# Second mixer of a two-block network: small stages placed between projections, attention heads in pairs, transposes as products with a diagonal of inverse sums

**Profiler page.** The page is one execution under the profiler, slowest core; times in us unless marked ns, Lnnn a source line. Parts: engine busy times, 40 slices in busy tenths (PEclk is TensorE's granted clock), DMA queues, the critical chain, the costliest instruction groups (busy, mean ns, idle before and its releaser), DMA issues.

```text
span 2859.0 us, 29410 instructions
## 1 busy us (share of the span) xinstructions
PE 2633.1 (92%) x12358; PEld 1936.5 (68%) x12358; DVE 1232.5 (43%) x1725; ACT 844.2 (30%) x1176; POOL 443.4 (16%) x353
## 2 busy tenths in 40 slices
PE   8999999999999999999999999999978668877774
PEld 6888887658888888888876578888864337532221
DVE  4333346525544345434375245534333664431114
ACT  4222332354322243222322543222232432210011
POOL 3201230003211232112200032202110002000001
PEclk9999999999999999999999999999989779989996
DMA  4233252102432323332322012333221000469992
GB/s 156 89 103 103 74 203 74 45 1 90 160 118 103 110 96 152 129 117 96 111 89 74 1 59 109 151 109 122 99 89 41 30 0 3 164 244 422 422 411 104
DMA packets 56217, 348.31 MB, mean 122 GB/s; under 512 B 6258, under 2 KB 6258, under 8 KB 19602
## 3 DMA queue, kind: packets, MB, share of 16 engines
q1 hardware_dynamic: 48690, 317.59, 29.6%
q0 software_dynamic: 4944, 20.40, 2.0%
q10 hardware_dynamic: 2448, 8.39, 0.7%
HBM read 329.59 MB, written 16.78 MB: 121 GB/s over the span
## 4 chain that ended last, share of the span: by engine, by line
PE 86%; DVE 5%; DMA 3%; ACT 2%; issue 2%; POOL 1%; POOLq 0%; SPq 0%; DVEq 0%; ACTq 0%
PE psum L201 86%; DMA expert_ring<-moe_in 1%; PE psum L204 1%; DMA expert_ring<-moe_down 1%; ACT mixer_arena L220 1%; DVE x L231 1%; DVE mixer_arena L228 1%; DVE mixer_arena L223 1%; ACT mixer_arena L219 1%; POOL square_sum L223 1%; DVE square_sum L231 1%; DVE mixer_arena L231 0%; DVE small L240 0%; DVE w_lo L223 0%; ACT h_hi L220 0%
## 5 line engine op out<-in xcount | busy, mean ns | idle before, releaser
L201 PE MATMUL psum<-h_hi,w_hi 128*128 128x512 f32 x1904 | 751.9, 395 | 11.2 <-ACT h_hi L220 9.5
L201 PE MATMUL psum<-h_lo,w_hi 128*128 128x512 f32 x1904 | 744.5, 391 | 2.0 <-POOL h_lo L223 1.1
L201 PE MATMUL psum<-h_hi,w_lo 128*128 128x512 f32 x1904 | 743.8, 391 | 0.0
L223 DVE TENSOR_TENSOR w_lo<-ring,w_hi 128x1024 fp32r<-128x1024 f32 x358 | 459.5, 1293 | 659.5 <-ACT w_hi L220 659.0
L220 ACT ACTIVATE w_hi<-ring 128x1024 fp32r<-128x1024 f32 x358 | 370.6, 1039 | 777.4 <-PE psum L201 732.2
L201 PEld LDWEIGHTS psum<-h_hi,w_hi 128*128 128x128 f32 x1904 | 359.2, 189 | 92.7 <-issue 15.7
L201 PEld LDWEIGHTS psum<-h_lo,w_hi 128*128 128x128 f32 x1904 | 359.2, 189 | 82.7 <-issue 4.2
L201 PEld LDWEIGHTS psum<-h_hi,w_lo 128*128 128x128 f32 x1904 | 358.9, 188 | 74.8
L201 PE MATMUL psum<-hidden_hi,w_hi 128*128 128x512 f32 x704 | 273.9, 389 | 0.0
L201 PE MATMUL psum<-hidden_lo,w_hi 128*128 128x512 f32 x704 | 273.9, 389 | 0.0
L201 PE MATMUL psum<-hidden_hi,w_lo 128*128 128x512 f32 x704 | 273.9, 389 | 0.0
(11 more groups left out here) (197 smaller groups left out, 2118.0 us busy)
## 6 DMA issues: line engine op xcount, KB each, us to landing
ring<-ffn_in SPq DMA_DIRECT2D x88, 1024.0 KB, 5.4
expert_ring<-moe_in SPq DMA_DIRECT2D x64, 1024.0 KB, 23.9
ring<-ffn_out SPq DMA_DIRECT2D x32, 1024.0 KB, 4.9
expert_ring<-moe_down SPq DMA_DIRECT2D x32, 1024.0 KB, 25.5
ring<-w_mod SPq DMA_DIRECT2D x24, 1024.0 KB, 4.9
ring<-mix_w_in SPq DMA_DIRECT2D x20, 1024.0 KB, 4.9
ring<-ffn_out SPq DMA_DIRECT2D x16, 512.0 KB, 4.3
ring<-mix_w_out SPq DMA_DIRECT2D x8, 1024.0 KB, 5.0
```

The source lines that it names most:

```text
L201: return self.e.matmul(out, lhsT, rhs, start=start, stop=stop, skip_group_check=loose) if self.e else UNBUILT
L223: return self.e.tensor_tensor(out, a, b, op) if self.e else UNBUILT
```

**Timings so far.**

- time, median of 3 runs: 2862.86 us (2861.29 to 2865.99)
- the profiled execution: 2860.88 us, span 2859.0 us
- TensorE matmul: 2633.1 us busy (92%)
- VectorE: 1232.5 us (43%)
- ScalarE: 844.2 us (30%)
- GpSimd: 443.4 us (16%)
- mean granted TensorE clock: 0.959

**Task.**

```python
def hybrid_mixer_2(h, ...):
    c_q, c_kv, k_rope, gq, gk, gv, gz, ga, gb, p = split_sizes(h @ w_in, IN_SIZES)   # 256,128,32,4x256,4,4,256
    y_mla = mla_attention(c_q, c_kv, k_rope, ...)   # 8 heads
    y_gdn = gdn_mixer(gq, gk, gv, gz, ga, gb, ...)  # 4 heads
    y_pool = pool_mixer(p, pool_w, pool_scale)
    return jnp.concatenate([y_mla, y_gdn, y_pool], axis=-1) @ w_out
def mla_attention(...):
    q = rms_norm_2(c_q, q_norm_g) @ w_uq      # per head 64 plain + 32 rotary
    kv = rms_norm_2(c_kv, kv_norm_g) @ w_ukv  # per head 64 key + 64 value
    # rotary on q's 32 and on the shared k_rope; s = q.k * scale, block-causal in chunks of 64
    p = softmax(s); out = p @ v
def gdn_mixer(...):
    qkv = silu(causal_depthwise_conv(concat(q, k, v), conv_w))   # 4 taps, 6 tiles of 128 channels
    q, k = l2_norm(q), l2_norm(k)
    g = -exp(a_log) * softplus(a + dt_bias); beta = sigmoid(b)
    o = gated_delta_rule(q, k, v, g, beta)
    return rms_norm_2(o, out_g) * silu(z)
# pool_mixer: trailing-window means (2, 4, 8, 16) minus the token, a 64x64 map, a scale
```

**Modification.** The projections are loaded and done in the order ckv, cq, gk, gq, gv, p, z, with the small stages between them on every engine. The first goes tile by tile over both halves. The columns of w_uq are ordered so that two heads give one product of 128 plain rows and one of 128 rows with the rotary parts, and odd heads keep their rotary rows (32 of zeros and 32) below the plain ones. Probabilities are no longer scaled: VectorE writes a diagonal of the inverse sums, and the transposes are products with that diagonal. Two heads are mixed into one bank with one epilogue. The gate rows and decay products use one bank (7) in place of several, in halves. The silu of z moves from the delta-rule stage to the end of the projections.

```diff
     def mixer2_tensor(e):
-        product(... "cq"); product(... "ckv")
...
-        for g in range(3):
-            product(e, KD, *h, PROJ2_BANKS[2 + g], ("g", g),
...
-        product(... "z"); product(... "p")
...
+        project("ckv", True)
+        project("cq")
...
+        project("gk")
...
+        for pr in range(MLA_HEADS // 2):
+            claim(e, K_BANKS[pr], uk_copied.at(("k", pr)), uk_copied_v.at(("k", pr)))
+            for i in range(2):
+                m = e.matmul(psum[rows_of(i), K_BANKS[pr], :], w[:, 2 * pr + i, 0:NOPE], tile2(CKV), True, True)
+            m.then_inc(*uk_product.inc(("k", pr)))
+        project("gq")
...
+        project("gv")
+        for pr in range(2):
+            query_tensor(e, pr)
+        for pr in range(2):
+            rope_tensor(e, ("q", pr), Q_BANKS[pr][0], tile2(Q_TEMP[pr % 2][0]))
+        project("p")
...
+        project("z")
+        for n in (2, 3, 0, 1):
+            claim(e, UNIT_BANKS[n], logged.at(("unit", n)))
+            e.wait_ge(*latent_square.at(("unit", n)))
+            e.matmul(psum[:, UNIT_BANKS[n], :], K("sum64"), tile2(UNIT_TILE[n]), True, True).then_inc(*gdn_sum.inc(n))
...
     def mixer2_vector(e):
...
+        gdn_conv_vector(e, 0)
+        gdn_conv_vector(e, 1)
+        split_lo(e, 2)
+        for pr in range(2):
+            rope_vector(e, pr)
+        gdn_conv_vector(e, 4)
+        gdn_conv_vector(e, 5)
+        split_lo(e, 2)
...
+        for pr in range(2, 4):
+            rope_vector(e, pr)
+        pool_levels_vector(e, 0)
+        pool_levels_vector(e, 1)
+        split_lo(e, 2)
+        for n in (2, 3, 0, 1):
+            e.wait_ge(*rooted.at(("unit", n)))
+            e.scalar_tensor_tensor(qkv_T(n), qkv_T(n), HEAD ** -0.5 if n < 2 else 1.0, tile2(UNIT_TILE[n]), ALU.mult,
+                                   ALU.mult).then_inc(*gdn_unit.inc(n))
...
     def mla_divide_vector(e, hd):
...
-            e.tensor_scalar(p, p, rs[:, at:at + 1], None, ALU.mult).then_inc(*mla_divided.inc((hd, t)))
+        e.tensor_tensor(diagonal(hd).rearrange("p (t n) -> p t n", t=NT), K("ident").unsqueeze(1).to_broadcast([P, NT, P]),
+                        rs[:, cs].unsqueeze(2).to_broadcast([P, NT, P]), ALU.mult).then_inc(*mla_divided.inc(hd))
...
+    def mla_turn_tensor(e, hd):
...
+                m = e.matmul(psum[:, FLIP_BANKS[bi], c:c + P], p[:, a0 + kt * P:a0 + (kt + 1) * P], dg[:, t * P:(t + 1) * P],
+                             True, True)
...
+    def mla_mix_tensor(e, pr):
...
+        for kt in range(NT):
+            off, n = SB_PART[kt][0], T - kt * P
+            e.wait_ge(*(uv_copied_a if kt % 2 else uv_copied).at(kt))
+            for hd in (2 * pr, 2 * pr + 1):
+                m = e.matmul(psum[rows_of(hd), MIX_BANK, kt * P:T], tile2(V_NAT + kt)[:, hd * HEAD:(hd + 1) * HEAD],
+                             flip(hd)[:, off:off + n], kt == 0, kt == NT - 1)
+        m.then_inc(*mla_mixed.inc(pr))
```

More of the change, by code:

```diff
@@ L327, in weight_loads @@
         yield from ffn_loads(io["ffn2_in"][layer], io["ffn2_out"][layer], io["w_mod"], 2 * layer * MOD_STEPS)
-    for j in range(7):
+    for j in (1, 0, 3):
         yield "split", io["w_in2"][j], SLOT
     yield "w_ukv", io["w_ukv"], MLA_HEADS * P
-    yield "w_uq", io["w_uq"], 2 * MLA_HEADS * QK
+    for j in (2, 4):
+        yield "split", io["w_in2"][j], SLOT
+    yield "w_uq", io["w_uq"], io["w_uq"].shape[1]
+    for j in (6, 5):
+        yield "split", io["w_in2"][j], SLOT
     for j in range(D // CW):
@@ L462, in three, with product @@
         return e.matmul(out, l_lo, r_hi, False, final)
-    def product(e, kt_n, hi, lo, hi_ready, lo_ready, banks, key, until):
+    def product(e, kt_n, hi, lo, hi_ready, lo_ready, banks, key, until, by_tile=False):
         k0 = 0
@@ L470, in product @@
             kn, b = SUBS[s][2] // CW, s % NSUB
[L471 to L481, removed]
+            for n, k in [(n, k) for k in range(kn) for n in range(2)] if by_tile else [(n, k) for n in range(2) for k in range(kn)]:
+                c = slice(k * CW + n * P, k * CW + n * P + P)
+                if k0 + k == 0:
+                    claim(e, banks[n], *until(n))
+                m = three(e, psum[:, banks[n], :], w_hi[:, b, c], w_lo[:, b, c], hi(k0 + k), lo(k0 + k),
+                          k0 + k == 0, k0 + k == kt_n - 1, (w_hi_ready.at(s), *hi_ready(k0 + k)),
+                          (w_lo_ready.at(s), *lo_ready(k0 + k)))
+                if k == kn - 1:
+                    done = [(key, n)] * (k0 + kn == kt_n) + [("sub", s)] * n
+                    if done:
+                        m.then_inc(*products.inc(*done))
             k0 += kn
@@ L1401, in mixer2_tensor @@
         m.then_inc(*ab_turned.inc(0))
-        for g in range(3):
-            product(e, KD, *h, PROJ2_BANKS[2 + g], ("g", g),
[L1404 to L1409, removed]
+        claim(e, 1, gate_vector.at("bias"))
@@ L1424, in mixer2_tensor @@
[L1424 to L1428, removed]
+        w = slot_of(RAW["w_ukv"])[:, 0:MLA_HEADS * P].rearrange("p (h c) -> p h c", c=P)
+        for pr in range(MLA_HEADS // 2):
[3 more added lines that the diff above has]
+            m.then_inc(*uk_product.inc(("k", pr)))
@@ new lines, in mixer2_tensor @@
+        project("gq")
+        for t in range(NT):
+            claim(e, V_BANKS2[t], (uv_copied_a if t % 2 else uv_copied).at(t))
+            e.matmul(psum[:, V_BANKS2[t], :], tile2(CKV)[:, t * P:(t + 1) * P], w[:, :, NOPE:P], True, True).then_inc(
+                *uk_product.inc(("v", t)))
+        claim(e, 7, gate_scalar.at("kd"))
+        e.wait_ge(*gate_vector.at("g"))
+        e.matmul(psum[:, 7, 0:16], K2("incl"), g_c, True, True)
+        e.matmul(psum[:, 7, 16:32], K2("later"), g_c, True, True).then_inc(*gate_product.inc("sums"))
@@ new lines, in mixer2_tensor @@
+        for hd in range(2):
+            mla_scores_tensor(e, hd)
+        for hd in range(MLA_HEADS):
+            mla_turn_tensor(e, hd)
+            if hd in (1, 6):
+                pool_tensor(e, 0 if hd == 1 else 1)
+            elif hd in (0, 2):
+                gate_rows_tensor(e, ("beta", "decay")[hd // 2], 0)
+            elif hd == 3:
+                decay_tensor(e, 0)
+            elif hd in (4, 5):
+                decay_scores_tensor(e, "aq"[hd - 4], 0)
+            if hd + 2 < MLA_HEADS:
+                mla_scores_tensor(e, hd + 2)
+            if hd in (0, 2):
+                gate_rows_tensor(e, ("beta", "decay")[hd // 2], 1)
+            elif hd == 3:
+                decay_tensor(e, 1)
+            elif hd in (4, 5):
+                decay_scores_tensor(e, "aq"[hd - 4], 1)
+            if hd % 2:
+                mla_mix_tensor(e, hd // 2)
@@ L1441, in mixer2_tensor @@
[L1441 to L1487, removed]
@@ L1549, in decay_scores_tensor @@
-    def decay_scores_tensor(e, key):
-        for par in range(2):
-            claim(e, 3 + par, decay_vector.at((key, par)))
+    def mla_turn_tensor(e, hd):
+        p, dg = prob(hd), diagonal(hd)
+        for bi in range(3):
+            claim(e, FLIP_BANKS[bi], (flipped_v if bi == 0 else flipped_a).at((hd, bi)))
+        e.wait_ge(*mla_divided.at(hd))
+        for t in range(NT):
+            a0 = sum((u + 1) * P for u in range(t))
+            for kt in range(t + 1):
+                _, bi, c = SB_PART[kt]
+                c += (t - kt) * P
+                m = e.matmul(psum[:, FLIP_BANKS[bi], c:c + P], p[:, a0 + kt * P:a0 + (kt + 1) * P], dg[:, t * P:(t + 1) * P],
+                             True, True)
+        m.then_inc(*mla_turned.inc(hd))
@@ L1627, in mixer2_vector @@
                 *gate_vector.inc(*["dt"] * (t == NT - 1)))
+        e.wait_ge(*rooted.at("ckv"))
+        e.scalar_tensor_tensor(tile2(CKV), tile2(CKV), W("kv_norm", 0, 1), tile2(39), ALU.mult, ALU.mult).then_inc(
+            *latent_normed.inc("ckv"))
+        split_lo(e, 2)
+        for pr in range(MLA_HEADS // 2):
+            e.wait_ge(*uk_product.at(("k", pr)))
+            e.tensor_copy(tile2(KF + 2 * pr + 1)[HIGH, :], psum[HIGH, K_BANKS[pr], :]).then_inc(*uk_copied_v.inc(("k", pr)))
+        split_lo(e, 1)
@@ new lines, in mixer2_vector @@
+        e.wait_ge(*tables_loaded.at("second"))
+        e.wait_ge(*rope_swapped.at("kr"))
+        e.tensor_tensor(kr_sine, psum[:, 6, :], K2("sin32"), ALU.mult).then_inc(*roped.inc(("kr", "turned")))
+        e.tensor_tensor(kr_turned, kr, K2("cos32"), ALU.mult).then_inc(*roped.inc())
+        e.wait_ge(*roped.now())
+        e.tensor_tensor(kr_turned, kr_turned, kr_sine, ALU.add).then_inc(*roped.inc("kr"))
+        e.wait_ge(*rooted.at("cq"))
+        for n in range(2):
+            e.scalar_tensor_tensor(tile2(CQ + n), tile2(CQ + n), W("q_norm", n, n + 1), tile2(40), ALU.mult,
+                                   ALU.mult).then_inc(*latent_normed.inc(*["cq"] * n))
@@ new lines, in mixer2_vector @@
+        gate_steps_vector(e)
+        gdn_conv_vector(e, 2)
+        split_lo(e, 1)
+        gdn_conv_vector(e, 3)
+        for t in (0, 2):
```

(136 more changed lines are left out.)

516 lines of the change are left out of this document (207 added, 309 removed).

**Predicted.** TensorE was taken to bound the kernel up to the projections' end; behind them neither TensorE nor VectorE is full, each waiting for the other. 2862.9 - 12 (small stages) - 47 (attention) gives 2804 us, range 2774 to 2830.

**Outcome.** The kernel now needs 2.5% less time.

The changed kernel takes 2793.22 us (median of 4, 2789.36 to 2795.2), the kernel before 2864.43 us beside it: a ratio of 0.9754, 95% interval 0.9741 to 0.9767, 71.2 us less. The profiled execution took 2789.36 us, its span is 2787.5 us, 71.5 us under that of before.

What follows compares the result with a forecast made beforehand.

Steps and rivals of the forecast that it cites:

- Small stages: Latent norms, keys, values, queries, rotary products and gates behind the projections: 54 us becomes 45, about 3 at the start, 12 saved.
- going tile by tile at the start: At the start of the projections, by-tile order gives back about 3 us.
- stalls under the projections: Under the projections, long VectorE pieces (convolution, pooling) stand ahead of weight splits: 8 us charged.
- Attention: In the attention loop, VectorE falls from 85 to 45 to 50 us; 133 us becomes 86, 47 saved.
- filling: In the attention loop, 10 us counted on top of the time of 8 heads.
- 9.5 us per head: In the attention loop, the chain of scores, maximum, exponentials and banks free again is the limit, about 9.5 us.
- VectorE loses some 10 us by the diagonals: In the attention loop, VectorE's four scalings per head, about 16 us in all, go, against 5.5 for the diagonals.
- Two heads in one bank: In the attention loop, VectorE loses half of the half-width epilogues; no separate size given.
- Work under the projections: VectorE and ScalarE work goes under the projections, charged only 8 us of stalls.
- Nothing behind the loop changes: Behind the attention loop, which ends as before with the last mixing product, no time is gained or lost.
- The other side: VectorE pieces starve the weight ring, unit norms hold the first head, heads keep their pace: 2875 us; slower had chance 0.03.

**Why the prediction was right, and where its steps missed.**

The forecast was 2804 us, range 2774 to 2830, faster; 2793.2 us was measured. The direction and the bulk held: before the change TensorE sat idle for over a third of the attention loop (47.6 of 128.3 us), most of it behind VectorE's queue, and many of the small stages behind the projections ran one engine at a time. The sum of its terms was 59 us; 71.2 were measured.

The cause, outright: TensorE waits less, and for a smaller part its own work is shorter. From the first projection product to the last mixing product the changed kernel is 64.8 us shorter (270.4 to 205.6); 41.2 us of that are idle time of TensorE (66.9 to 25.7) and 23.6 us busy time (203.5 to 179.8). In the loop the granted clock was 0.74 before and is 0.88 now; how many of the 23.6 us the clock gave, how many the fewer products, and whether the clock rose by the shorter waits, no run separates.

The gain comes in three steps of about equal size. With the convolutions, silu, unit norms and window sums only moved from the attention loop to a place just ahead of it, the kernel took 2863.5 us, as before (2863.7 us): the loop was 30.3 us shorter and the part ahead 32.5 us longer. Against that kernel, the changed kernel with all projections kept in front took 2815.2 us, 48.3 less. Of these, 23.7 us are in the part ahead of the first maximum of scores (176.8 to 153.1 us): 3.4 us under the projections, of which the first goes tile by tile, and 20.5 us behind them, by the rewritten small stages together with the side work beside them (10.7 us less work of TensorE and 9.8 us less idle time). 22.6 us are in the loop (95.8 to 73.2 us). The last 22.0 us (2815.2 to 2793.2) are the order, with the small stages between the projections.

- *Small stages, 12 us forecast.* This term was mis-sized. First projection to first scores fell from 142.1 to 120.1 us, 22.0 us. TensorE's work was sized about right: its busy time there fell by 8.4 us (122.7 to 114.3), where 6.5 were forecast for the small stages (39.5 to 33) and about 3 more for going tile by tile at the start, which gave 3.4. The waits were not. The 54 us that I took for the small stages began at 2178 us, where the window was cut; the last projection product of before starts at 2173.9, so they took 59 us, and 3 of the 5 us cut off were waiting. What was left of the waits was charged at 12 us, 8 for stalls under the projections and 4 for the unit norms; TensorE was idle for 5.8 us, 5.2 of them in one wait on a copy of values behind two convolutions. The first scores did not wait for the unit norms, the first maximum did.
- *Attention, 133 to 86 us forecast, 47 saved.* The size held: first scores to the last mixing product is 128.3 us before and 85.4 after, 42.9 saved. The make-up did not. I had 10 us of filling and 9.5 us per head, set by the chain of scores, maximum and exponentials. The filling is 17.3 us, most of it one wait of 15.0 us while VectorE finishes pooling, two splits and the unit norms. The rest is 68.1 us with TensorE busy for 63.2: the heads go at TensorE's pace, 8.5 us each. The two errors cancel, so that the size held is in part luck. VectorE was busy for 54.4 us of the 85.4, not for 45 to 50: 11.9 us of pooling, splits and unit norms fell behind the first scores.
- *VectorE loses some 10 us by the diagonals.* In the old loop the scalings took 16.2 us, as forecast, but in the changed kernel with scalings put back they take 12.2 us against 5.5 for the diagonals, and VectorE's busy time in the loop differs by only 3.7 us (46.2 to 42.5). No time comes of it: with scaling and transposes put back the changed kernel took 2794.4 us, 1.2 more. I left out that a head's products with the diagonal cost TensorE 2.50 us against 1.31 us for transposes. In the old kernel, where VectorE holds TensorE up, the diagonals alone gave 4.4 us, with a granted clock over the loop of 0.84 in place of 0.74; which of the two gave the time stays open.
- *Two heads in one bank.* With heads mixed one by one the changed kernel took 2796.7 us, 3.5 more, with overlapping intervals; the loop was 4.3 us longer. One head's mixing takes 2.34 us, a pair's 2.37, and each head's product has 64 output rows, one half of the 128. The Trainium skill, "TensorEngine Tiling (Array Packing)", section "When to Use Tiling", gives a twofold column tiling for 64 stationary columns; the trace agrees.
- *A part that I did not price: where the preparation of the delta rule stands.* Half of it now stands between a head's transposes and the next scores, in TensorE's waits. With all of it behind the scores and mixing, as it was, the changed kernel took 2804.5 us, 11.3 more. Of the loop's 22.6 us, this is 11.0 and the pairing 4.3; some 7 us are not placed by single edits. The granted clock of the two loops is 0.80 and 0.90.
- *Work under the projections was taken as free but for stalls.* It is not. With three of four convolution taps and the window sums left out, 28 VectorE instructions, the changed kernel was 15.4 us shorter from the first projection to the last mixing, and the old kernel's loop 19.8 us.
- *Nothing behind the loop changes.* From the start of the last mixing product to the end the changed kernel is 6.9 us shorter. From the last mixing to the first expert load it is 4.1 us shorter (75.7 to 71.6): 2.1 us are that mixing itself, which ran at the lower clock in the old kernel (4.50 us against 2.37). Two silu with two table loads behind it are gone too, but TensorE was busy all the while they ran (2366.5 to about 2370.2 us), so their share is not shown. The other 2.7 us lie in the expert stage. The whole last part spans 487.5 to 498.1 us over the ten kernels measured, so I read no cause into those.
- *The other side, 2875 us, if long VectorE pieces starved the weight ring.* That starvation did not appear: from the first projection product to the first scores TensorE is busy for 114.3 of 120.1 us, and between 2178 and 2211 us throughout, at a clock of 1.00. The unit norms did hold the first head, as part of the 15.0 us above.

**What to carry to other kernels.**

Look for a new place in which the loaded engine is idle while the bound engine works: here the side work moved just ahead of the loop gave 0 us, and laying it with the small stages between the projections gave 22. Even there it is not free, as what waits behind it in the same queue comes later: leaving 28 of its instructions out gave another 15.4 us. Before pricing a trade between engines, price both sides in rows: a product with a diagonal saves VectorE a pass and costs TensorE almost twice a transpose (2.50 against 1.31 us per head). Where one engine's program has waits of a few microseconds, put independent pieces of that size into them, in halves if need be; here it was 11 us, without any work removed.

**What the runs showed of the hardware.**

With transposes in place of products with a diagonal, the same last mixing (16 pieces) after the same wait of 1.05 us took 4.54 us against 2.37: the lower of the two levels of TensorE's clock, 1.2 against 2.4 GHz. The granted clock from the first maximum to the last mixing was 0.85 with transposes and 0.90 with products, though the stretch was as long. What TensorE did ahead of it in both was one head's turning (2.40 us of transposes after a wait of 3.34 us, or 2.50 us of products after 0.71). The two waits differ, so these runs do not separate the kind of work from the idle time. The Trainium skill, "TensorE: Matmul & The Clock Gate", section "Part 4: PE-mode transpose", says that transposes do not count as busy for the clock as products do; by that rule the products with the diagonal would buy clock, and this trace agrees in direction.

Other rows speak for the idle time. In the same kernel with transposes, the head's turning ahead of the wait of 3.34 us took 1.31 us at a granted clock of 1.00. And in the old kernel with diagonals, a head's products with the diagonal took 4.09 us in place of 2.50 behind a wait of 4.22 us, so products run at the lower clock there too:

```profile
2336.07 4.09 PE L201 MATMUL psum<-mixer_arena 128*128 128x128 f32 x20 [4.22 <-DVE mixer_arena L223]
```

The diagonals alone in the old kernel gave 4.4 us, and in its profiled run the last mixing took 2.34 us in place of 4.50.
